# Feed-forward end: eight down products held back behind the last up projections, and their additions behind the last convolution

### What does this kernel compute?

```python
def dwconv3(x, w):
    xp = jnp.pad(x, ((0, 0), (1, 1), (0, 0)))
    return xp[:, :-2] * w[0] + xp[:, 1:-1] * w[1] + xp[:, 2:] * w[2]

def conv_ffn(h, w_up, conv_w, w_down):
    u = dwconv3(h @ w_up, conv_w)
    a, bval = u[..., :D_FF], u[..., D_FF:]
    return (jax.nn.silu(a) * bval) @ w_down

def reference(...):
    ...
    for l in range(DEPTH):
        ...
        hf = modulate(rmsnorm(lat, norm2[l]), m_lat[:, 3], m_lat[:, 4])
        lat = lat + m_lat[:, 5][:, None, :] * conv_ffn(hf, w_up[l], w_conv_ffn[l], w_down[l])
        ...
    return rmsnorm(lat, final_norm)
```

### What was edited?

Of the downs of group 4, which are spread over the projections of group 5, the last eight (tile 4, all output chunks) are taken out of the spread. The 32 that remain in the first layer (24 in the second) are spread anew over the same five spots. TensorE does the eight after the last projections and the downs spread there, VectorE adds them after the whole of the last convolution part and ahead of the vectors of the next layer and of `last_adds`.

```diff
@@ def downs_of(l): @@
     for g in range(1, len(GROUPS)):
         spots = [(g, jj, p) for jj in range(len(GROUPS[g])) for p in range(2)][1:]
         todo = [(g - 1, ti, dch) for ti in full_tiles(l) for dch in range(8)]
+        if g == len(GROUPS) - 1:
+            where["rest"] = todo[-8:]
+            todo = todo[:-8]
         for n, s in enumerate(spots):
             where[s] = todo[n * len(todo) // len(spots):(n + 1) * len(todo) // len(spots)]
     return where
@@ TensorE, end of the feed-forward block of a layer @@
                                 for d in downs:
                                     down(l, *d)
+                for d in where["rest"]:
+                    down(l, *d)
@@ VectorE, end of the feed-forward block of a layer @@
                 for n, (g, jj, p) in enumerate(spots):
                     conv_part(GROUPS[g][jj], p, where.get(spots[n + 1], []) if n + 1 < len(spots) else [])
+                for d in where["rest"]:
+                    add_down(l, *d)
                 if l < DEPTH - 1:
                     vectors(l + 1)
```

### What did one profiled run look like?

One profiled execution on the slowest core, in us unless ns is written; L12 is line 12 of the kernel. 1 busy time (PEld: TensorE's weight loads), 2 busy tenths in 40 slices (PEclk: granted clock), 3 DMA queues, 4 the chain that ended last, 5 costly groups with the idle time before them and its releaser, 6 DMA issues.

```text
span 2924.9 us, 44270 instructions; the slowest of 8 cores (2913.1 to 2924.9 us)
## 1 busy us (share of the span) xinstructions
PE 2697.5 (92%) x14156; PEld 1217.9 (42%) x14156; DVE 1830.0 (63%) x2473; ACT 1459.0 (50%) x2128; POOL 469.3 (16%) x507
## 2 busy tenths in 40 slices
PE   3788999989999899999987889999999989999996
PEld 3445333244545345555443342222444434444443
DVE  0524565555546688888896135555444568888897
ACT  5725999922224653333238259999222265333235
POOL 0101111133433200000000001111444330000000
PEclk8999999999999999999998999999999999999998
DMA  9553232021211220222100300001122122122202
GB/s 219 99 116 58 49 61 48 15 45 27 39 27 27 44 44 15 44 42 39 31 8 19 92 16 4 4 4 24 37 46 46 27 37 44 19 40 44 44 15 116
DMA packets 44158, 129.86 MB, mean 44 GB/s; under 512 B 4384, under 2 KB 5536, under 8 KB 43936
## 3 DMA queue, kind: packets, MB, share of 16 engines
q0 software_dynamic: 31264, 94.52, 18.6%
q1 hardware_dynamic: 12672, 32.50, 3.4%
HBM read 213.12 MB, written 8.39 MB: 76 GB/s over the span
## 4 chain that ended last, share of the span: by engine, by line
PE 78%; DVE 7%; ACT 7%; DMA 4%; issue 3%; POOL 1%; DVEq 0%; ACTq 0%; SPq 0%; POOLq 0%
PE ps L737 77%; ACT mreg L1258 2%; DMA big<-x 2%; DMA mreg<-dftl 2%; DVE rs L1547 1%; ACT hT L1149 1%; ACT hT L1128 1%; ACT hT L1275 1%; DVE tb L1507 1%; DVE tf L1540 0%; PE ps L825 0%; DVE big L1596 0%; ACT L1132 0%; PE ps L1102 0%; ACT mreg L1128 0%
## 5 line engine op out<-in xcount | busy, mean ns | idle before, releaser
L737 PE MATMUL ps<-hT,ring 128*128 128x512 bf16 (+1 forms) x6416 | 1424.7, 371 | 23.9 <-ACT hT L1275 7.4
L737 PEld LDWEIGHTS ps<-hT,ring 128*128 128x128 bf16 x6416 | 629.1, 98 | 719.4 <-issue 52.3
L1258 ACT ACTIVATE mreg<-ps 128x1024 bf16<-128x1024 f32 (+1 forms) x584 | 552.5, 1035 | 41.1 <-PE ps L737 37.5
L1268 ACT ACTIVATE tb<-ps 128x512 bf16<-128x512 f32 (+1 forms) x288 | 164.3, 572 | 486.1 <-PE ps L737 469.8
L1161 ACT ACTIVATE pbuf<-ps 128x512 bf16<-128x512 f32 (+1 forms) x396 | 219.8, 569 | 368.8 <-PE ps L737 293.7
L737 PE MATMUL ps<-mreg,VA 128*128 128x512 bf16 (+1 forms) x1168 | 354.7, 386 | 8.4 <-DVE tf L1540 8.0
L1424 DVE SCALAR_TENSOR_TENSOR latT<-ps,vecs,latT 128x512 f32<-128x512 f32 x384 | 281.4, 746 | 84.8 <-PE ps L737 84.4
L1586 DVE TENSOR_TENSOR tf<-ps,tb 128x512 f32<-128x512 f32 (+1 forms) x216 | 142.8, 661 | 279.8 <-ACT tb L1268 113.3
L737 PE MATMUL ps<-big,KTt 64*128 64x512 bf16 (+1 forms) x1168 | 229.3, 387 | 36.5 <-ACT mreg L1258 28.9
L737 PE MATMUL ps<-big,mreg 128*128 128x512 bf16 (+1 forms) x864 | 228.6, 373 | 23.6 <-DVE big L1660 23.1
L1764 POOL TENSOR_TENSOR rs<-rs,tf 128x512 f32<-128x512 f32 (+1 forms) x144 | 173.5, 1205 | 387.8 <-DVE tf L1586 386.7
(11 more groups left out here) (119 smaller groups left out, 2607.1 us busy)
## 6 DMA issues: line engine op xcount, KB each, us to landing
ring<-wmod POOLq DMA_DIRECT2D x48, 512.0 KB, 6.4
ring<-win POOLq DMA_DIRECT2D x48, 512.0 KB, 7.1
ring<-wup POOLq DMA_DIRECT2D x44, 512.0 KB, 5.3
big<-x SPq DMA_DIRECT2D x4, 2048.0 KB, 20.1
mreg<-dftl SPq DMA_DIRECT2D x32, 256.0 KB, 3.1
out<-hT SPq DMA_DIRECT2D x4, 2048.0 KB, 7.8
mreg<-wdn POOLq DMA_DIRECT2D x24, 256.0 KB, 6.1
cbt<-wbr POOLq DMA_DIRECT2D x16, 320.0 KB, 8.2
```

The source lines that it names most:

```text
L737: ins = e.matmul(out, a, b, start=start and i == 0, stop=stop and i == n - 1)
L1258: e.activation(out=mh2_at(n)[:, :, 0:W], in_=ps[:, b0:b0 + 2, 0:W], func=AF.Exp, scale=0.125).then_inc(*up(exp_done, n, frees=[("s", l, pi ...
L1268: e.activation(out=tb_at(n, CW[ti]), in_=bank("g", l, c, ti, i)[:, 0:CW[ti]], func=AF.Sigmoid).then_inc(*up(gate_done, n, frees=[("g", l, ...
```

### What were the times without the change?

| what | value |
|---|---|
| timed runs: lowest, median, highest | 2927.33, 3223.67, 3261.54 us |
| profiled execution, its own time | 2926.55 us |
| its span (slowest of 8 cores; the others from 2913.1) | 2924.9 us |
| PE busy | 2697.5 us (92%) |
| DVE busy | 1830.0 us (63%) |
| ACT busy | 1459.0 us (50%) |
| POOL busy | 469.3 us (16%) |
| chain that ended last | PE 78%, DVE 7%, ACT 7%, DMA 4%, issue 3% |
| L737 PE products of hT and ring (projections) | 1424.7 us busy, x6416 |
| L1424 DVE additions of downs (512 wide) | 281.4 us busy, x384 |

### What was expected?

The prediction took VectorE's idle time at the feed-forward ends as what is won: 4 us in the second layer and 1.5 us in the first, about 5.5 us, giving 2922 us against 2927.33 us (lowest run before), range 2913 to 2931 us.

### Faster or slower?

Run time stayed within half a per cent, down by 0.34%.

The changed kernel is faster by a third of a per cent: the ratio of its time to the time before is 0.9966, with a 95% interval of 0.9950 to 0.9981, which on 2928.3 us (the median before over 22 runs) is 10 us, and 5.6 to 14.6 us by the interval. The medians over all runs (3008.39 us after, 2928.3 us before) don't show this, because in many executions of either kernel the cores of one die had a lower granted clock than the others; the ratio compares the undisturbed executions, whose median is 2919.4 us after and 2927.3 us before, 7.9 us apart. Two of the 17 that stand for the kernel before, at 2949.2 and 2949.6 us, draw the 10 us up; the other 15 lie between 2924.8 and 2933.8 us. The profiled execution of the changed kernel took 2922.15 us, with a span of 2920.6 us.

What follows compares the result with a forecast made beforehand.

Steps and rivals of the forecast that it cites:

- That the last hid would be complete about 5.3 us earlier: End of each feed-forward block: eight additions moved behind the convolutions let VectorE complete the last hid some 5.3 us earlier.
- That the held additions, which fill the banks, would bound TensorE's start: Behind the last hid: held downs fill all eight banks, so TensorE starts the last group only as additions free them.
- That only VectorE's idle time is won: Second layer's end: 2.6 us of VectorE waits filled plus about 1.5 us of shorter waits, 4 us of up to 5.3.
- The 1.5 us for the first layer: First layer's end: the next layer's vectors already fill the place, with 1.00 us of idle; a gain of 1.5 us.
- The sum: Whole kernel: the gains of both layers together, about 5.5 us, 0.2%.
- The strongest other side: Both layers: TensorE's projections pace VectorE, hid comes no earlier, held additions cost 5.3 us each, 2938 us; no separate chance given.

### Why was the prediction right, and where its reasons were not?

The main cause of the gain: at the end of the second layer TensorE starts the downs of the last group (blocks 19 to 21) 5.07 us earlier, and the whole tail behind them follows. Positions in this section are means of the 8 cores, counted from the product that completes hid of block 18 in the same layer. On this count TensorE starts them at 58.99 us where it was 64.06 us; its last matmul comes 5.46 us and the end of the kernel 5.42 us earlier. With the downs held back in the second layer alone, the end moved by the same 5.4 us and the kernel took 0.9982 of its time before (0.9971 to 0.9993).

**That the last hid would be complete about 5.3 us earlier** was right in kind and a little low in the second layer: 5.15 us in the first layer, 6.39 us in the second. Eight additions of 0.66 us make 5.3 us. Beside that, while VectorE worked off the convolutions of blocks 19 to 21 in the second layer, it had five longer waits for spread downs, 3.0 us together, and after the change three short ones, 0.6 us. The two together would make 7.7 us; the rest is put down, by the timeline and not by a run, mainly to the gaps of 0.1 us that stand between convolution operations where no addition fills them.

**That the held additions, which fill the banks, would bound TensorE's start** was right. TensorE starts 1.47 us behind the completion of hid, where it was 0.15 us before, and the wait is for an addition that frees a bank. That turns the 6.39 us into 5.07 us. The price is 1.32 us and not the 5.3 us of all held additions. Only half of it is VectorE's: the first held addition ends 0.66 us behind hid. The other 0.66 us TensorE's queue spends on six more waits that stand in it behind the one for the bank. Their conditions had long been met, but the trace has them about 0.1 us apart. On the profiled core of the changed kernel the first held addition ends at 2859.12 us. The view of the waits in TensorE's queue (PEldq) from 2858 to 2860 us has eight, the first at 2859.2 us, seven of them ahead of the first matmul at 2859.94 us:

```profile
L248 PEldq EVENT_SEMAPHORE  x8: 51/51/51, 2859.2 to 2860.0; - x8
```

Before the change the last wait ahead of the first matmul was the one for hid, and the others had been passed during the gap.

**That only VectorE's idle time is won, 2.6 us of waits behind TensorE's gap and 1.5 us of shorter waits within the last group, 4 us in the second layer**, is the step that failed. The first addition of the last group did come 2.96 us earlier, much as this sum has it, but the end came 5.42 us earlier, because TensorE's start and not VectorE's additions sets the tail. Two runs show it. When VectorE was given needless work there, so that the additions began 0.87 us later and TensorE's start stayed where it was, the end did not come later (120.63 us against 120.87 us); VectorE had about that much waiting to give, so the run says nothing of a longer delay. And when the eight additions were put back among the operations of the last convolution, with the eight downs still behind the projections, the last hid came only 2.10 us earlier than before, TensorE started 2.11 us earlier, and the end came 2.43 us earlier in place of 5.42 us. So it isn't enough that TensorE does the moved matmuls in its gap: that alone brought 2.4 of the 5.4 us. What pays most is that VectorE has less to do before the product for which TensorE waits.

**The 1.5 us for the first layer**, where the next layer's vectors already fill VectorE's idle time, was right, as far as the runs can tell. The first addition of the last group came 0.98 us earlier and the first scaling of the next norm 1.6 us. VectorE completed hid 5.15 us earlier and paid 5.3 us for the held additions, and the idle microsecond ahead of the next layer's vectors was saved. The lead was 0.7 us at the fourth key head of the second layer, 2.0 us at the fifth and last, and about 1.1 us by that layer's feed-forward end, with an uncertainty of 0.6 us; with the downs held back in the first layer alone the mean span of a core was 1.3 us shorter (2917.3 against 2918.6 us, with a standard error of 0.4 us).

That so little is left of the 5.15 us has the vectors as its first reason. What goes along with the changes of the lead behind them is TensorE's clock. The busy times and the granted clock (PEclk, a share of full speed) of one window behind the feed-forward end, for cores 1 and 4 of the kernel before:

```profile
core 1: us, PE busy (x) PEld busy (x) DVE busy (x) ACT busy (x) POOL busy (x), PEclk, DMA share, GB/s
1535.00:1725.00 190.00, 153.41 (x1002) 84.02 (x999) 81.93 (x121) 96.85 (x178) 8.23 (x10) 0.93 0.20 47
...
core 4: us, PE busy (x) PEld busy (x) DVE busy (x) ACT busy (x) POOL busy (x), PEclk, DMA share, GB/s
1535.00:1725.00 190.00, 149.61 (x981) 81.59 (x978) 79.57 (x113) 92.71 (x168) 10.52 (x12) 0.92 0.19 47
```

and of the changed kernel:

```profile
core 1: us, PE busy (x) PEld busy (x) DVE busy (x) ACT busy (x) POOL busy (x), PEclk, DMA share, GB/s
1535.00:1725.00 190.00, 151.84 (x979) 82.86 (x979) 81.39 (x117) 93.90 (x171) 10.51 (x12) 0.90 0.20 47
...
core 4: us, PE busy (x) PEld busy (x) DVE busy (x) ACT busy (x) POOL busy (x), PEclk, DMA share, GB/s
1535.00:1725.00 190.00, 153.17 (x980) 83.06 (x978) 81.15 (x120) 94.85 (x175) 8.23 (x10) 0.90 0.20 47
```

The mean over the eight cores is 0.93 before, 0.91 with the change and 0.91 with the downs held back in the first layer alone; in the three other runs, whose first layer is as before, it is 0.92 to 0.93. The difference of 0.02 on 190 us is 4 us' worth of full speed, or some 8 us more at 1.2 GHz in place of 2.4. TensorE is not the limit everywhere in this window, so the cost is less than that. That the clock is the cause was not tried by a run of its own.

**The sum** of 5.5 us, 4 + 1.5, was low by about 1 us: by the traces it is 5.4 + 1.1 = 6.5 us, and by the mean spans of the cores, with each layer changed alone, 5.4 + 1.3 = 6.7 us. That the predicted time came near owes something to luck, since the larger term rested on the wrong engine. The timed interval of the whole change, 5.6 to 14.6 us, holds 6.5 us. Its middle, 10 us, is drawn up by two executions of the kernel before, at 2949 us; by the mean span of a core the whole change is worth 5.7 us (2918.6 to 2912.9 us). The two were timed at different times, between which the kernel before itself differed by 1.8 us (medians of 2927.3 and 2925.5 us), so whether the two layers' gains add up in full stays open.

**The strongest other side**, TensorE's projections pacing VectorE so that hid comes no earlier and the held additions cost 5.3 us a layer, did not happen: hid came 5.15 and 6.39 us earlier. The held downs left TensorE's stream ahead of the last projections too, and with them went most of VectorE's waits there. In the run with the additions put back among the convolution's operations these waits were 0.6 us in place of 3.0 us all the same, and hid came 2.10 us earlier.

### What carries over to other kernels?

At a boundary between two stages, look for the engine whose first instruction behind its idle gap starts the chain to the end, and ask what the engine that releases it does before the release: work that can be put behind the release is worth its time, up to what the released engine then waits for in its place (here 6.39 us became 5.07 us through one addition that frees a PSUM bank, and the six waits queued behind that wait). Put the wait that is met last behind the others in the queue: by the trace that could be worth some 0.6 us here, an estimate from six waits about 0.1 us apart that no run tried. Moving work into an idle engine's gap pays only if the chain through that gap gets shorter. And where the moved work stands ahead of the next thing on the critical chain, as with the first layer's additions and vectors, the same move gives little: 0.98 of 5.15 us at that place.

### What did the hardware show that was not expected?

The same edit changed TensorE's granted clock in opposite ways at two places. At the end of the second layer the idle gap ahead of the last group's downs was 6.19 us in place of 11.25 us. From TensorE's start there to its last matmul, the granted clock was then 0.962 in place of 0.955 (means of the 8 cores), and that part of the tail took 49.9 us in place of 50.3 us. At the end of the first layer the gap was 7.64 us in place of 11.90 us on the profiled cores, and the clock of a window of 190 us behind it fell from 0.93 to 0.91. The loss doesn't lie just behind the gap. Counted from TensorE's first down behind it, the clock fell from 0.83 to 0.79 in the stretch from 20 to 50 us and from 0.89 to 0.83 in that from 95 to 130 us (means of the 8 cores), and by 0.02 or less in the other stretches up to 200 us. With the downs held back in the first layer alone these two stretches had 0.78 and 0.83. The work behind that point is the same in all these kernels, and only its timing differs; which wait brings the clock down stays open.

The Trainium skill says, on its page "TensorE: Matmul & The Clock Gate", Part 1, that a hardware monitor sets the clock by how busy TensorE has been recently, and that the ramp costs less than 1% of a typical kernel's span. The traces fit the first; the whole cost of the ramp is measured by no run here. They do show that a change of it can matter for a small gain: the 4 us' worth of clock are 0.14% of the span, and the whole change is worth 0.34% by the timed ratio.
